# A hybrid encoder on one Trainium2 core: the heads of the odd layer's mixer placed between half blocks of its two projections

## Chip, cores and metric

The kernel runs on one core of one Trainium2 chip. The metric is device time of one execution in microseconds (us); the median of several runs is compared. Five engines work side by side, each through its own list of instructions in order, and meet at semaphores: PE (TensorE, matrix products; PEld is its weight load), DVE (VectorE), ACT (ScalarE), POOL (GpSimd) and SP (SyncE, which here only issues transfers).

## What is computed

Two post-norm layers over 256 tokens of width 1024. The change touches one stage alone, the mixer of the odd layer (differential attention) with the norm behind it:

```python
def diff_attention(q, k, v, lam, lambda_init, subln_w):
    # q, k: (B, 2H, S, hd) rotary-encoded; v: (B, H, S, 2hd); H = 8, hd = 64
    def one_block(qblk):
        scores = jnp.einsum('bhqd,bhkd->bhqk', qblk, k).astype(F32) * (hd ** -0.5)
        p = jax.nn.softmax(scores, axis=-1).reshape(bsz, h, 2, C_Q_BLOCK, s)
        a = (p[:, :, 0] - lam * p[:, :, 1]).astype(v.dtype)
        return jnp.einsum('bhqk,bhkd->bhqd', a, v)
    ...
    return rms_norm(out, subln_w) * (1.0 - lambda_init)

def odd_mixer(x, w_in, lam_params, subln_w, w_out, cos, sin, lambda_init):
    q, k, v = jnp.split(x @ w_in, 3, axis=-1)          # w_in: 1024 x 3072
    q = apply_rope(heads(q, 2 * C_HEADS, C_HEAD_DIM), cos, sin)
    k = apply_rope(heads(k, 2 * C_HEADS, C_HEAD_DIM), cos, sin)
    ...
    o = diff_attention(q, k, v, lam, lambda_init, subln_w)
    return merge_heads(o) @ w_out                      # w_out: 1024 x 1024
# x = layer_norm(alpha * x + odd_mixer(x)); then a top-2-of-8 mixture of experts
```

## The kernel before

**Products.** Every float32 product is made of three in a faster form: a weight tile is rounded to `whi` by ACT (`split_hi`, L279), the rest `wlo = raw - whi` is made by DVE (`split_lo`, L286), and PE adds `hi*hi + hi*lo + lo*hi` (L305 to L307). The 256 tokens are two token tiles `t`. A block is 512 columns of a weight matrix; it is worked on as four weight tiles `j` of two 128-row chunks each, so a tile is 12 products and a block 48. There are four `whi`/`wlo` buffers, one for each `j`: ACT may round tile `j` of the next block only when PE has used tile `j` of this one (semaphore `tile_used`), DVE follows ACT (`hi_done`), PE follows DVE (`lo_done`).

**Odd mixer, in order.** The input projection is six blocks (q, k, v, two each), written to PSUM banks 0, 1 and 2, 3 in turn and copied out to `proj2` by ACT (token tile 0, L571) and DVE (token tile 1, L867). POOL rotates q and k in four steps (L479 to L482). PE transposes q behind the fifth block and k behind the sixth (L1499), ACT and DVE copy them to `qkT2`. Then the eight heads run one behind the other: PE `map_scores` (L1523), DVE `map_max` (L1055, L1057), ACT `map_exps` (L706), DVE `combine` (L1066 to L1070), PE `map_turn` (transposes, L1407), ACT `move_maps` (L714), PE `map_values` (L1539). Scores lie in banks 0 to 3, turned maps in 4 and 5, values of four heads in 6 and 7. Each half of the heads is normed (ACT squares, DVE sums, POOL the power -1/2, L452), the result is transposed (L1256) and split, and the output projection follows: one block of columns as four tiles, then the last block by token tile (L1271 to L1273) so that the norm of token tile 0 runs under token tile 1.

**What sets the order.** No scheduler: each engine's list is the order of the calls in its own function (`act`, `dve`, `pe`, `pool`, `sp`), written by hand, and an engine that waits for a semaphore holds all that stands behind it. SP loads raw weight tiles two groups ahead (`load_group`).

Of the kernel before, what the change touches and what calls it, by code (L numbers as in the profile page):

```python
# [23 lines left out]
P = 128  # L24
# [20 lines left out]
NB = 512  # L45
# [62 lines left out]
def trunk(nc, a, c, out):  # L108

    with ExitStack() as ctx:  # L110
# [131 lines left out]
        rope2_pool = sem("rope2_pool")  # L242
# [10 lines left out]
        rows_done, out_sent = sem("rows_done"), sem("out_sent")  # L253

# [67 lines left out]

        def up_src(w1, w3, b):
            return [w[:, 4 * j:4 * j + 4, bass.ds(b * NU, NU)] for w in (w1, w3) for j in range(2)]
# [20 lines left out]
        GATHER_AFTER = 2  # L345

# [30 lines left out]
        def _(sp):  # L377
# [15 lines left out]
            with sp.Fori(0, 3) as q:  # L393
                for par in range(2):
                    load_group(sp, Q_IN2 + q, par, G_SQ, sq_src(w_in2, 2 * q + par))
            for par in range(2):
                load_group(sp, Q_OUT2, par, G_SQ, sq_src(w_out2, par))
# [37 lines left out]
        def _(pool):  # L435
# [95 lines left out]
            for u, (col, t) in enumerate((col, t) for col in (0, D) for t in range(NT)):  # L531
                if t == 0:
                    pool.wait_ge(in_act, 10 + 2 * col // D)
                    pool.wait_ge(in_dve, 10 + 2 * col // D)
                if u:
                    pool.wait_ge(rope2_pool, 2 * u)
                rotate(proj2[:, t, col:col + D], t, rtP, rope2_pool)
            rms_heads(1, on2, sub[:, None, None, :].broadcast_to([P, NT, 4, 128]), proj2[:, :, 0:512])
            for t in range(NT):
                pool.wait_ge(r_ms, 3 + t)  # L540
                rsqrt(vec[:, 40 + 4 * t:44 + 4 * t], vec[:, 32 + 4 * t:36 + 4 * t], 1.0 / AD).then_inc(r_rs, 1)
# [9 lines left out]
        def _(act):  # L551
# [129 lines left out]
            with act.Fori(0, 2) as q:  # L681
                in_block(Q_IN2 + q, 0, proj2, q * 2 * NB, (Q_IN2 + q, 1))
                in_block(Q_IN2 + q, 1, proj2, q * 2 * NB + NB, (Q_IN2 + q + 1, 0))
            def queries_keys(half):

                for b in (0, 2):
                    act.wait_ge(bt_ps, 4 + 4 * half + b + 1)
                    k0 = 8 * half + 2 * b
                    nc.scalar.copy(qkT2[:, k0:k0 + 2, :].rearrange("p k s -> p (k s)"), psum[:, 4 + b, :]).then_inc(bt_act, 1)

            in_block(Q_IN2 + 2, 0, proj2, 4 * NB, (Q_IN2 + 2, 1))
            queries_keys(0)
            in_block(Q_IN2 + 2, 1, proj2, 5 * NB, (Q_OUT2, 0))
            queries_keys(1)


            act.wait_ge(lam_s, 1)
            nc.scalar.activation(vec[:, 90:92], vec[:, 88:90], ACT.Exp).then_inc(lam_x, 1)

            def map_exps(h):  # L700
                p = h % 2
                act.wait_ge(c_mx, h + 1)
                if h >= 2:
                    act.wait_ge(c_a, h - 1)
                for u in range(4):
                    nc.scalar.activation(eP[p][:, u // 2, u % 2, :], psum[:, 2 * p + u // 2, (u % 2) * S:(u % 2 + 1) * S],  # L706
                                         ACT.Exp, bias=vec[:, 16 + 4 * p + u:17 + 4 * p + u], scale=CD ** -0.5,
                                         accum_out=vec[:, 48 + 4 * p + u:49 + 4 * p + u]).then_inc(c_e, 1)

            def move_maps(h):  # L710
                act.wait_ge(c_tp, h + 1)
                if h >= 2:
                    act.wait_ge(c_av, h - 1)
                nc.scalar.copy(aT[h % 2][:].rearrange("p s t -> p (s t)"), psum[:, 4 + h % 2, :]).then_inc(c_te, 1)  # L714

            map_exps(0)
            map_exps(1)
            for h in range(CH):
                move_maps(h)
                if h + 2 < CH:  # L720
                    map_exps(h + 2)
                if h == 4:
                    keep_square(sq2, on2, c_av, 4)
            act.wait_ge(c_av, 8)
            act.wait_ge(heads_out, 2)
            for t in range(NT):
                nc.scalar.activation(sq2[:, t], psum[:, 6 + t, :].rearrange("p (h c) -> p h c", h=4), ACT.Square).then_inc(r_sq, 1)
            transposed_hi(4)
            split_hi(act, Q_OUT2, 1, G_SQ)
# [79 lines left out]
        def _(dve):  # L809
# [218 lines left out]
            with dve.Fori(0, 2) as q:  # L1028
                in_block(Q_IN2 + q, 0, proj2, q * 2 * NB, (Q_IN2 + q, 1))
                in_block(Q_IN2 + q, 1, proj2, q * 2 * NB + NB, (Q_IN2 + q + 1, 0))  # L1030

            dve.wait_ge(lm_in, 16)
            lam4 = lamv[:].rearrange("p (a b) c -> p a b c", b=2)
            link(nc.vector.tensor_tensor(lam4[:, :, 0, :], lam4[:, :, 0, :], lam4[:, :, 1, :], ALU.mult))
            nc.vector.tensor_reduce(vec[:, 88:90], lam4[:, :, 0, :], AX_X, ALU.add).then_inc(lam_s, 1)
            dve.wait_ge(sub_in, 16)
            link(nc.vector.tensor_scalar(sub[:], sub[:], 1.0 - LAMBDA_INIT, None, ALU.mult))
            def queries_keys(half):
                for b in (1, 3):
                    dve.wait_ge(bt_ps, 4 + 4 * half + b + 1)  # L1040
                    k0 = 8 * half + 2 * b
                    nc.vector.tensor_copy(qkT2[:, k0:k0 + 2, :].rearrange("p k s -> p (k s)"), psum[:, 4 + b, :]).then_inc(bt_dve, 1)

            in_block(Q_IN2 + 2, 0, proj2, 4 * NB, (Q_IN2 + 2, 1))
            queries_keys(0)
            in_block(Q_IN2 + 2, 1, proj2, 5 * NB, (Q_OUT2, 0))
            queries_keys(1)
            dve.wait_ge(lam_x, 1)
            link(nc.vector.tensor_tensor(vec[:, 92:93], vec[:, 91:92], vec[:, 90:91], ALU.subtract))
            link(nc.vector.tensor_scalar(vec[:, 92:93], vec[:, 92:93], -LAMBDA_INIT, None, ALU.add))  # L1050

            def map_max(h):
# [3 lines left out]
                                             psum[:, 2 * p:2 * p + 2, :].rearrange("p m (t s) -> p (m t) s", t=2), AX_X, ALU.max))  # L1056
# [3 lines left out]
            def combine(h):  # L1060
# [5 lines left out]
                link(nc.vector.reciprocal(vec[:, 64 + 4 * p:68 + 4 * p], vec[:, 48 + 4 * p:52 + 4 * p]))  # L1066
                link(nc.vector.tensor_scalar(vec[:, 80 + 2 * p:82 + 2 * p], vec[:, 66 + 4 * p:68 + 4 * p], vec[:, 92:93], None, ALU.mult))
                for t in range(NT):
                    link(nc.vector.tensor_scalar(eP[p][:, 1, t, :], eP[p][:, 1, t, :], vec[:, 80 + 2 * p + t:81 + 2 * p + t], None, ALU.mult))
                    ins = nc.vector.scalar_tensor_tensor(aP[p][:, t, :], eP[p][:, 0, t, :], vec[:, 64 + 4 * p + t:65 + 4 * p + t],  # L1070
                                                         eP[p][:, 1, t, :], ALU.mult, ALU.add)
                ins.then_inc(c_a, 1)

            map_max(0)
            map_max(1)
            for h in range(CH):
                combine(h)
                if h + 2 < CH:
                    map_max(h + 2)
                if h == 5:  # L1080
                    sum_squares(1, sq2)
            dve.wait_ge(heads_out, 2)
            for t in range(NT):
                dve.wait_ge(r_sq, 3 + t)
                nc.vector.tensor_reduce(vec[:, 32 + 4 * t:36 + 4 * t], sq2[:, t], AX_X, ALU.add).then_inc(r_ms, 1)
            for t in range(NT):
                dve.wait_ge(r_rs, t + 1)
                link(nc.vector.tensor_tensor(on2[:, t], psum[:, 6 + t, :].rearrange("p (h c) -> p h c", h=4),
                                             vec[:, 40 + 4 * t:44 + 4 * t, None].broadcast_to([P, 4, 128]), ALU.mult))
                nc.vector.tensor_tensor(proj2[:, t, 512:1024].rearrange("p (h c) -> p h c", h=4), on2[:, t],  # L1090
                                        sub[:, None, :].broadcast_to([P, 4, 128]), ALU.mult).then_inc(mix_done, 1)
            transposed_lo(4)
            out_projection(2, Q_OUT2, (q_moe(0), 0, G_UP))
# [152 lines left out]
        def _(pe):  # L1246
# [243 lines left out]
            square_block(Q_IN2, 0, 0, turned=16)  # L1490
            square_block(Q_IN2, 1, 2)
            def queries_keys(half):
                for b in range(4):
                    if half:
                        pe.wait_ge(bt_dve if b % 2 else bt_act, 3 + b // 2)
# [199 lines left out]
```

## Time and profile before

| | us |
|---|---|
| median of 3 runs (lowest, highest) | 1432.34 (1428.77, 1434.25) |
| the profiled execution: first to last instruction (span) | 1432.0 |
| of it the stage of the change, first product of the input projection to last of the output projection | 143.1 (441.3 to 584.4) |

The page gives of the profiled execution its span alone, which is 0.3 us below the median; what lies around the span is not shown apart. A share of busy time says little here, since the kernel is a chain of stages; the stage is read through stretches of time, through the list of instructions with the idle time ahead of them, and through the clock granted to PE, which is 1.00 or 0.50 of full speed, or a mean of both in a stretch where it changes.

### The profile page before, as it was taken

To read this page: it belongs to the slowest core of one execution; us is meant where nothing else is said; L and a number is where in the kernel's file an instruction comes from. 1 tells how busy PE (TensorE), PEld (TensorE's weight loads), DVE (VectorE), ACT (ScalarE), POOL (GpSimd) and SP (SyncE) were. 2 spreads that over 40 slices of the span, in tenths; PEclk is the share of its full clock that TensorE was granted. 3 is DMA by queue.
4 is the path that set the end of the run, shared out by engine and by line. 5 is a ranking of instruction groups with operands and counts; after the bars stand their busy time and mean duration, and the time that the engine had idled before them with its cause. 6 is when DMAs were issued, how large, how long until landed. Compare 5 with 4: busy or idle time off the path is not lost.

```text
span 1432.0 us, 20794 instructions
## 1 busy us (share of the span) xinstructions
PE 1340.4 (94%) x7430; PEld 1221.9 (85%) x7430; DVE 1095.1 (76%) x1056; ACT 841.0 (59%) x884; POOL 117.3 (8%) x91
## 2 busy tenths in 40 slices
PE   6997898999898976799999999999999999999995
PEld 5887787999686865699899899898998998998994
DVE  4777646444455995669889889989989888898987
ACT  3555333433333463267768767768667677687772
POOL 1044201000001922100000000000000000000001
PEclk9998878999998997799999999999999999999998
DMA  9552025665345531769999999999999999999980
GB/s 331 184 191 68 1 87 175 183 198 188 118 118 178 166 125 25 240 237 329 344 331 347 358 327 346 364 321 342 360 330 346 365 326 347 330 346 355 370 305 31
DMA packets 227056, 359.02 MB, mean 251 GB/s; under 512 B 8400, under 2 KB 155984, under 8 KB 226880
## 3 DMA queue, kind: packets, MB, share of 16 engines
q1 hardware_dynamic: 225344, 351.50, 71.9%
q0 software_dynamic: 1664, 6.88, 1.4%
q8 instruction: 30, 0.49, 0.2%
q14 instruction: 18, 0.15, 0.0%
HBM read 357.30 MB, written 1.05 MB: 250 GB/s over the span
## 4 chain that ended last, share of the span: by engine, by line
PE 86%; DVE 9%; issue 2%; ACT 1%; POOL 1%; DMA 1%; SPq 0%; DVEq 0%; ACTq 0%
PE psum L305 25%; PE psum L307 24%; PE psum L306 24%; DVE wlo L286 3%; PE psum L1583 2%; PE psum L1597 1%; PE psum L1423 1%; DMA raw<-in_ev_w_in 1%; DVE x L837 1%; PE psum L1256 1%; PE psum L1359 1%; PE psum L1339 1%; PE psum L1407 1%; PE psum L1273 1%; PE psum L1399 1%
## 5 line engine op out<-in xcount | busy, mean ns | idle before, releaser
L286 DVE TENSOR_TENSOR wlo<-raw,whi 128x1408 fp32r<-128x1408 f32 (+2 forms) x500 | 794.6, 1608 | 229.4 <-ACT whi L279 224.6
L279 ACT CAST whi<-raw 128x1408 fp32r<-128x1408 f32 (+2 forms) x500 | 661.6, 1328 | 343.5 <-PE psum L307 312.8
L305 PE MATMUL psum<-whi,xe_hi 128*128 128x352 f32 x1024 | 332.4, 325 | 1.3 <-DVE mv L1215 1.3
L307 PE MATMUL psum<-whi,xe_lo 128*128 128x352 f32 x1024 | 330.6, 323 | 0.0
L306 PE MATMUL psum<-wlo,xe_hi 128*128 128x352 f32 x1024 | 330.4, 323 | 0.0
L305 PEld LDWEIGHTS psum<-whi,xe_hi 128*128 128x128 f32 x1024 | 192.4, 188 | 2.0 <-issue 1.4
L305 PE MATMUL psum<-whi,xT_hi 128*128 128x352 f32 (+1 forms) x512 | 186.3, 364 | 8.3 <-DVE wlo L286 6.1
L306 PEld LDWEIGHTS psum<-wlo,xe_hi 128*128 128x128 f32 x1024 | 192.4, 188 | 0.6
L307 PEld LDWEIGHTS psum<-whi,xe_lo 128*128 128x128 f32 x1024 | 192.4, 188 | 0.0
L306 PE MATMUL psum<-wlo,xT_hi 128*128 128x352 f32 (+1 forms) x512 | 185.2, 362 | 0.0
L307 PE MATMUL psum<-whi,xT_lo 128*128 128x352 f32 (+1 forms) x512 | 184.7, 361 | 0.0
L305 PE MATMUL psum<-whi,hTe_hi 128*128 128x512 f32 x352 | 140.6, 399 | 0.0
L306 PE MATMUL psum<-wlo,hTe_hi 128*128 128x512 f32 x352 | 139.3, 396 | 0.0
L307 PE MATMUL psum<-whi,hTe_lo 128*128 128x512 f32 x352 | 139.2, 395 | 0.0
L305 PEld LDWEIGHTS psum<-whi,xT_hi 128*128 128x128 f32 x512 | 98.2, 192 | 20.7 <-issue 6.7
L307 PEld LDWEIGHTS psum<-whi,xT_lo 128*128 128x128 f32 x512 | 98.3, 192 | 10.6
L306 PEld LDWEIGHTS psum<-wlo,xT_hi 128*128 128x128 f32 x512 | 98.3, 192 | 10.1
L451 POOL TENSOR_SCALAR ln_rs<-mv 128x1 f32<-128x1 f32 x8 | 4.9, 612 | 1086.4 <-DVE mv L830 1086.1
L307 PEld LDWEIGHTS psum<-whi,hTe_lo 128*128 128x128 f32 x352 | 66.2, 188 | 15.9
L306 PEld LDWEIGHTS psum<-wlo,hTe_hi 128*128 128x128 f32 x352 | 66.2, 188 | 15.3
L305 PEld LDWEIGHTS psum<-whi,hTe_hi 128*128 128x128 f32 x352 | 66.2, 188 | 15.2
L762 ACT ACTIVATE silu_e<-psum 128x352 f32<-128x352 f32 x64 | 29.7, 464 | 37.6 <-PE psum L307 37.6
(244 smaller groups left out, 1305.3 us busy)
## 6 DMA issues: line engine op xcount, KB each, us to landing
raw<-in_od_w SPq DMA_DIRECT2D x256, 704.0 KB, 6.1
raw<-in_od_w SPq DMA_DIRECT2D x94, 768.0 KB, 6.2
raw<-in_ev_w SPq DMA_DIRECT2D x32, 704.0 KB, 4.2
raw<-in_ev_w_in SPq DMA_DIRECT2D x32, 512.0 KB, 5.4
raw<-in_od_w SPq DMA_DIRECT2D x30, 512.0 KB, 6.1
raw<-in_od_w_in SPq DMA_DIRECT2D x24, 512.0 KB, 3.8
raw<-in_ev_w SPq DMA_DIRECT2D x12, 768.0 KB, 4.5
raw<-in_ev_w_out SPq DMA_DIRECT2D x8, 512.0 KB, 4.4
```

What stands on the lines that cost most here:

```text
L279: nc.scalar.copy(whi[j][:, 0:kc * n], src[:, 0:kc * n]).then_inc(hi_done, 1)
L286: nc.vector.tensor_tensor(wlo[j][:, 0:kc * n], src[:, 0:kc * n], whi[j][:, 0:kc * n].bitcast(F32), ALU.subtract).then_inc(lo_done, 1)
L305: nc.tensor.matmul(ps, hi[:, k, t0:t0 + P], w_h, start=(k == first_k), stop=False)
L306: nc.tensor.matmul(ps, hi[:, k, t0:t0 + P], w_l, start=False, stop=False)
L307: last = nc.tensor.matmul(ps, lo[:, k, t0:t0 + P], w_h, start=False, stop=(k == last_k))
L762: nc.scalar.activation(silu_e[:, b % 2, :], psum[:, 2 * (b % 2), 0:NU], ACT.Silu).then_inc(m_silu, 1)
L837: ins = nc.vector.tensor_tensor(v, v, gains[:, 0, :], ALU.mult)
L1256: ins = nc.tensor.transpose(psum[:, 4 + 2 * t + kb, kk * P:(kk + 1) * P], src(4 * kb + kk, t), ident)
L1273: ins = nc.tensor.matmul(ps, lo[:, k, t * P:(t + 1) * P], w_h, start=False, stop=(k == last_k))
L1339: nc.tensor.matmul(dst, lf_hi[:, t, d, h * AD:(h + 1) * AD], m, start=True, stop=False)
L1359: ins = nc.tensor.matmul(dst, k_[:, ts * P:(ts + 1) * P], q_[:, tt * P:(tt + 1) * P], start=True, stop=True)
L1583: ins = nc.tensor.matmul(psum[:, 4 + k // 4, (k % 4) * P:(k % 4 + 1) * P], xn[:, t, k * P:(k + 1) * P], pick[:, t, :], start=(t == 0), sto ...
```

## The change

In the odd mixer alone:

- The blocks of the input projection come in the order q, k, v of heads 0 to 3, then q, k, v of heads 4 to 7 (`IN2_ORDER`). The third to sixth all stand in banks 2 and 3 (`IN2_BANK`), and each waits for the one before it to be copied out (`IN2_AFTER`).
- Rotary goes from POOL to DVE, one step for each of the four q and k blocks, over both token tiles.
- Heads 0 to 3 stand between half blocks of the fourth to sixth block of the input projection, heads 4 to 7 behind and between the halves of the first half of the output projection, which is now split by rows of its weights: the first half (chunks 0 to 3, both blocks of columns) needs heads 0 to 3 alone, the last half runs by token tile behind all heads.
- Scores and turned maps share banks (4, 5 and 0, 1), so `map_scores(h)` waits for `move_maps(h - 2)`.
- `combine` folds the first map's denominator into the norm behind it: it has two instructions less for each head. The norm is done for heads 0 to 3 and for heads 4 to 7, with DVE writing `proj2` directly.

Cut to its core (the lists of calls are shown by a line or two; their order is below):

```diff
+        IN2_ORDER = (0, 2, 4, 1, 3, 5)
+        IN2_BANK = (0, 2, 0, 2, 2, 2)
+        IN2_AFTER = (None, None, 0, 1, 3, 4)
+        QK_BANK, MAP_BANK, MIX_BANK, OUT2_BANK = (4, 6, 4, 0), (4, 0), (6, 4), (2, 0)
...  # POOL
-            for u, (col, t) in enumerate((col, t) for col in (0, D) for t in range(NT)):
...
-                rotate(proj2[:, t, col:col + D], t, rtP, rope2_pool)
-            rms_heads(1, on2, sub[:, None, None, :].broadcast_to([P, NT, 4, 128]), proj2[:, :, 0:512])
+            for g in range(2):
+                pool.wait_ge(h_ms, g + 1)
+                rsqrt(hrs[:, g].rearrange("p t h -> p (t h)"), hms[:, g].rearrange("p t h -> p (t h)"), 1.0 / AD).then_inc(h_pw, 1)
...  # ACT
+            def evict(i):
+                act.wait_ge(tile_used, group_used(*in2_group(i)))
+                nc.scalar.copy(proj2[:, 0, IN2_ORDER[i] * NB:(IN2_ORDER[i] + 1) * NB], psum[:, IN2_BANK[i], :]).then_inc(in_act, 1)
...
+            split(3, 3)
             map_exps(0)
+            split(4, 0)
             map_exps(1)
...
+            split(4, 1)
+            move_maps(0)
+            split(4, 2)
+            evict(3)
...  # DVE
+            def rotate(i):
...
+                nc.vector.tensor_tensor(A, both, cos, ALU.mult)
+                link(nc.vector.tensor_tensor(B, both, sin, ALU.mult))
+                for t in range(NT):
+                    nc.vector.tensor_tensor(half[:, t, :, 0, :], Ah[:, t, :, 0, :], Bh[:, t, :, 1, :], ALU.subtract)
+                    ins = nc.vector.tensor_tensor(half[:, t, :, 1, :], Ah[:, t, :, 1, :], Bh[:, t, :, 0, :], ALU.add)
+                ins.then_inc(rope2_done, 1)
...
+            def combine(h):
...
+                link(nc.vector.reciprocal(rden[:, h, :], den[:, h, :]))
+                link(nc.vector.scalar_tensor_tensor(cmap[:, h, :], rden[:, h, 2:4], vec[:, 92:93], den[:, h, 0:2], ALU.mult, ALU.mult))
+                for t in range(NT):
+                    ins = nc.vector.scalar_tensor_tensor(aP[p][:, t, :], eP[p][:, 1, t, :], cmap[:, h, t:t + 1],
+                                                         eP[p][:, 0, t, :], ALU.mult, ALU.add)
...
+            def normal_heads(g):
+                dve.wait_ge(h_pw, g + 1)
...
+                        ins = nc.vector.scalar_tensor_tensor(proj2[:, t, col:col + 128], psum[:, 6 + t, h * 128:h * 128 + 128],
+                                                             hrs[:, g, t, h:h + 1], sub[:], ALU.mult, ALU.mult)
+                    ins.then_inc(mix_done, 1)
...  # PE
+            def in2_tiles(i, *js):
+
+                if js[0] == 0 and IN2_AFTER[i] is not None:
+                    pe.wait_ge(in_act, 8 + IN2_AFTER[i] + 1)
+                    pe.wait_ge(in_dve, 8 + IN2_AFTER[i] + 1)
...
             def map_scores(h):
...
                 if h >= 2:
-                    pe.wait_ge(c_e, 4 * (h - 1))
...
+                    pe.wait_ge(c_te, h - 1)
...
+            in2_tiles(3, 2, 3)
+            map_turn(0)
+            in2_tiles(4, 0, 1)
+            map_values(0)
+            map_turn(1)
+            map_scores(2)
+            in2_tiles(4, 2, 3)
```

In the text below a block `i` of the input projection is counted 0 to 5 in its new order, `(i, j)` is its weight tile `j`, blocks 6 and 7 are the first and the last half of the output projection, `split(i, j)` is the rounding of a weight tile on ACT and its rest on DVE, `evict(i)` the copy of a block out of PSUM.

The new lists at the three places that the prediction speaks of:

**ACT, from the exponentials of head 0 to the copy of block 3.** `whi` is a rounded weight tile, `eP` the exponentials of a head, `aT` its turned maps, `proj` the copy of a block. Before, where the heads begin:

```order
L279 CAST whi_60<-raw_52 128x1024 [waits tile_used,raw_full3]
L689 COPY qkT_105<-psum 128x512 [waits bt_ps] x2
L698 ACT_TABLE_LOAD
L698 ACTIVATE vec<-vec 128x2 [waits lam_s]
L706 ACTIVATE eP_106,vec<-psum,vec 128x256 [waits c_mx]
L706 ACTIVATE eP_106,vec<-psum,vec 128x256 x3
L706 ACTIVATE eP_107,vec<-psum,vec 128x256 [waits c_mx]
L706 ACTIVATE eP_107,vec<-psum,vec 128x256 x3
L714 COPY aT_110<-psum 128x512 [waits c_tp]
```

and of the changed kernel:

```order
L709 ACTIVATE eP_106,den<-psum,vec 128x256 [waits c_mx]
L709 ACTIVATE eP_106,den<-psum,vec 128x256 x3
L284 CAST whi_57<-raw_49 128x1024 [waits tile_used,raw_full0]
L709 ACTIVATE eP_107,den<-psum,vec 128x256 [waits c_mx]
L709 ACTIVATE eP_107,den<-psum,vec 128x256 x3
L284 CAST whi_58<-raw_50 128x1024 [waits tile_used,raw_full1]
L717 COPY aT_110<-psum 128x512 [waits c_tp]
L284 CAST whi_59<-raw_51 128x1024 [waits tile_used,raw_full2]
L692 COPY proj_104<-psum 128x512 [waits tile_used]
```

All six blocks were copied out ahead of the first exponential before; now the copy of block 3 stands behind two heads' exponentials, three roundings and a copy of turned maps that waits for PE.

**DVE, from the maxima of head 4 to the rest of the normed heads.** `vec` takes maxima, `hrs` the factors of the norm, `xT_lo` the rest of the turned normed heads. Before, the same work on head 2 and behind:

```order
L1055 TENSOR_REDUCE vec<-psum 128x4 [waits c_s]
L1057 TENSOR_SCALAR vec<-vec 128x4 [waits dve_link]
L1066 RECIPROCAL vec<-vec 128x4 [waits c_tp,c_e]
L1067 TENSOR_SCALAR vec<-vec 128x2 [waits dve_link]
L1069 TENSOR_SCALAR eP_106<-eP_106,vec 128x256 [waits dve_link]
L1070 SCALAR_TENSOR_TENSOR aP_108<-eP_106,vec 128x256 [waits dve_link]
```

and of the changed kernel:

```order
L1117 TENSOR_REDUCE vec<-psum 128x4 [waits c_s]
L1119 TENSOR_SCALAR vec<-vec 128x4 [waits dve_link]
L1145 TENSOR_TENSOR hrs<-hrs,rden 128x8 [waits h_pw]
L1149 SCALAR_TENSOR_TENSOR proj_104<-psum,hrs,sub 128x128 [waits dve_link]
L1149 SCALAR_TENSOR_TENSOR proj_104<-psum,hrs,sub 128x128 x7
L291 TENSOR_TENSOR wlo_63<-raw_51,whi_59 128x1024 [waits hi_done]
L1117 TENSOR_REDUCE vec<-psum 128x4 [waits c_s]
L1119 TENSOR_SCALAR vec<-vec 128x4 [waits dve_link]
L1087 COPY proj_104<-psum 128x512 [waits tile_used]
L291 TENSOR_TENSOR wlo_64<-raw_52,whi_60 128x1024 [waits hi_done]
L1156 TENSOR_TENSOR xT_lo<-psum,xT_hi 128x4x128 [waits t_hi] x2
```

The norm of heads 0 to 3, the rests of two weight tiles and the copy of block 5 stand now between the maxima of heads 4 and 5 and behind them.

**PE, heads 4 to 7.** The pieces of the heads in the changed kernel behind the first quarter of the output projection (before, `map_scores(h + 2)` stood ahead of `map_turn(h)` and waited for the exponentials, `c_e`):

```order
L1675 MATMUL psum<-qkT_105 128x256 [waits c_te,bt_dve,bt_act]
L1675 MATMUL psum<-qkT_105 128x256 x3
L1700 MATMUL psum<-proj_104,aT_111 128x128 [waits c_te]
L1700 MATMUL psum<-proj_104,aT_111 128x128 x3
L1675 MATMUL psum<-qkT_105 128x256 [waits c_te,bt_dve,bt_act]
L1675 MATMUL psum<-qkT_105 128x256 x3
L1683 MATMUL psum<-small,aP_108 128x128 [waits c_a]
L1683 MATMUL psum<-small,aP_108 128x128 x3
```

These are scores of head 6, values of 5, scores of 7, maps of 6 turned; each waits for another engine.

## Rows read from the trace of the kernel before

**Rows 1.** Busy us and clock by stretch of the stage; share and rate of transfers last.

```profile
core 0: us, PE busy (x) PEld busy (x) DVE busy (x) ACT busy (x) POOL busy (x), PEclk, DMA share, GB/s
441.30:584.40 143.10, 122.38 (x592) 100.21 (x592) 111.25 (x131) 64.80 (x124) 51.04 (x27) 0.90 0.43 133
441.30:513.10 71.80, 71.27 (x320) 59.11 (x320) 59.87 (x39) 29.94 (x35) 41.46 (x16) 0.97 0.62 195
513.10:562.50 49.40, 29.22 (x176) 23.16 (x176) 39.49 (x79) 26.76 (x83) 8.50 (x8) 0.76 0.12 43
```

**Rows 2.** PE instructions in time: start, us, operation, count, [idle before, releaser].

```profile
441.29 0.80 PE L305 MATMUL psum<-whi,xT_hi 128*128 128x512 f32 x1 [0.55 <-DVE xT_lo L820]
...
446.51 0.40 PE L306 MATMUL psum<-wlo,xT_hi 128*128 128x512 f32 x1
...
510.66 1.91 PE L1499 MATMUL psum<-small,proj 128*128 128x128 f32 x16
...
519.14 2.08 PE L1523 MATMUL psum<-qkT 64*128 64x256 f32 x8 [3.97 <-ACT eP L706]
...
524.79 0.66 PE L1407 MATMUL psum<-small,aP 128*128 128x128 f32 x4 [0.36 <-DVE aP L1070]
525.29 1.06 PE L1539 MATMUL psum<-proj,aT 128*128 128x128 f32 x8
526.28 1.13 PE L1523 MATMUL psum<-qkT 64*128 64x256 f32 x8
```

**Rows 3.** PE instructions in time, behind the heads.

```profile
549.38 1.12 PE L1407 MATMUL psum<-small,aP 128*128 128x128 f32 x4 [4.24 <-DVE aP L1070]
...
558.31 3.65 PE L1256 MATMUL psum<-small,proj 128*128 128x128 f32 x16 [4.41 <-DVE proj L1090]
562.51 0.50 PE L305 MATMUL psum<-whi,xT_hi 128*128 128x512 f32 x1 [0.55 <-DVE xT_lo L820]
...
584.18 0.39 PE L1273 MATMUL psum<-whi,xT_lo 128*128 128x512 f32 x1
```

**Rows 4.** DVE instructions in time.

```profile
450.32 1.23 DVE L286 TENSOR_TENSOR wlo<-raw,whi 128x1024 fp32r<-128x1024 f32 x1 [1.54 <-ACT whi L279]
...
467.21 10.60 DVE L286 TENSOR_TENSOR wlo<-raw,whi 128x1024 fp32r<-128x1024 f32 x4 [0.86 <-ACT whi L279]
...
515.70 1.23 DVE L1055 TENSOR_REDUCE vec<-psum 128x4 f32<-128x1024 f32 x1
...
517.03 1.22 DVE L1055 TENSOR_REDUCE vec<-psum 128x4 f32<-128x1024 f32 x1
...
519.12 0.18 DVE L1066 RECIPROCAL vec<-vec 128x4 f32<-128x4 f32 x1 [0.67 <-ACT eP L706]
...
519.99 0.48 DVE L1070 SCALAR_TENSOR_TENSOR aP<-eP,vec 128x256 f32<-128x256 f32 x1
...
558.80 0.69 DVE L1090 TENSOR_TENSOR proj<-proj,sub 128x512 f32<-128x512 f32 x1
```

**Rows 5.** ACT instructions in time.

```profile
454.78 0.59 ACT L571 COPY proj<-psum 128x512 f32 x1 [1.77 <-PE psum L307]
...
462.84 1.05 ACT L279 CAST whi<-raw 128x1024 fp32r<-128x1024 f32 x1 [1.67 <-PE psum L307]
465.65 0.59 ACT L571 COPY proj<-psum 128x512 f32 x1 [1.76 <-PE psum L307]
...
517.16 0.47 ACT L706 ACTIVATE eP<-psum,vec 128x256 f32<-128x256 f32 x1 [2.28 <-DVE vec L1057]
...
518.97 0.48 ACT L706 ACTIVATE eP<-psum,vec 128x256 f32<-128x256 f32 x1
```

**Rows 6.** POOL instructions in time.

```profile
541.80 1.67 POOL L452 TENSOR_TENSOR vec<-vec,neg_half 128x8 f32<-128x8 f32 x1
```

**Rows 7.** Busy us and clock in stretches of 2 us (columns as in Rows 1).

```profile
518.00:520.00 2.00, 0.86 (x4) 0.77 (x6) 1.19 (x6) 2.00 (x11) 0.00 (x0) 0.50 0.62 232
...
562.00:564.00 2.00, 1.49 (x6) 1.24 (x7) 1.15 (x2) 0.58 (x1) 0.00 (x0) 1.00 0.04 8
```

More of the change, by code:

```diff
@@ L716, in _ @@
+            evict(1)
+            split(2, 3)
+            split(3, 0)
+            move_turned(0)
+            split(3, 1, 2)
+            evict(2)
+            move_turned(1)
+            split(3, 3)
             map_exps(0)
+            split(4, 0)
             map_exps(1)
[L718 to L729, printed above, removed]
+            split(4, 1)
+            move_maps(0)
+            split(4, 2)
+            evict(3)
+            split(4, 3)
+            move_maps(1)
+            split(5, 0)
+            map_exps(2)
+            split(5, 1)
@@ new lines, in _ @@
+            move_maps(2)
+            split(5, 2)
+            map_exps(3)
+            evict(4)
+            split(5, 3)
+            split(6, 0)
+            move_maps(3)
+            split(6, 1)
+            move_turned(2)
+            squares(0)
+            split(6, 2)
+            move_turned(3)
+            map_exps(4)
+            evict(5)
+            split(6, 3)
+            mixed_hi(0)
+            map_exps(5)
+            split(7, 0)
+            move_maps(4)
+            split(7, 1)
@@ L1074, in _ @@
+            link(nc.vector.tensor_tensor(vec[:, 92:93], vec[:, 91:92], vec[:, 90:91], ALU.subtract))
+            link(nc.vector.tensor_scalar(vec[:, 92:93], vec[:, 92:93], -LAMBDA_INIT, None, ALU.add))
+            split(2, 2)
+            evict(1)
+            split(2, 3)
+            rotate(1)
+            split(3, 0)
+            move_turned(0)
+            split(3, 1, 2)
+            evict(2)
+            move_turned(1)
+            split(3, 3)
             map_max(0)
             map_max(1)
[L1076 to L1081, printed above, removed]
@@ new lines, in _ @@
+            split(6, 0)
+            move_turned(2)
+            split(6, 1)
+            mean_squares(0)
+            move_turned(3)
+            map_max(4)
+            normal_heads(0)
+            split(6, 2)
+            map_max(5)
+            evict(5)
+            split(6, 3)
+            mixed_lo(0)
+            combine(4)
+            split(7, 0)
+            combine(5)
+            split(7, 1)
+            map_max(6)
+            map_max(7)
+            combine(6)
+            combine(7)
@@ new lines, in _ @@
+            mean_squares(1)
+            split(7, 2)
+            normal_heads(1)
+            split(7, 3)
+            mixed_lo(1)
+            for t in range(NT):
+                for half in range(2):
+                    if t == 0:
+                        dve.wait_ge(quarter_done, half + 1)
+                    else:
+                        dve.wait_ge(tile_used, 2 * GT * Q_OUT2 + GT + 2 * half + 2)
+                    residual(OUT2_BANK[half], half, t)
+                mean_var(t)
+                if t == NT - 1:
+                    split_lo(dve, q_moe(0), 0, G_UP, js=(0,))
+                normalize(2, t)
@@ L1552, in _ @@
[L1552 to L1555 removed]
+            in2_tiles(3, 2, 3)
[5 more added lines that the diff above has]
+            in2_tiles(4, 2, 3)
+            map_values(1)
+            map_turn(2)
```

325 lines of the change are left out of this document (218 added, 107 removed).

## Prediction

> **What bounds the kernel now.** Read first the stretches of time [rows 1]. The stage takes 143.1 us, and PE is busy for 122.4 of them. In the input projection (441.3 to 513.1) PE is busy for 71.3 of 71.8 us although its clock starts low; in the heads and the norm behind them (513.1 to 562.5) for 29.2 of 49.4, at a mean clock of 0.76. So PE bounds the projections, and the chain PE, DVE, ACT, DVE, PE, ACT, PE of the heads bounds the rest. Read next what PE would need if it never waited. A block goes from copy to copy in 10.87 us [rows 5], six are 65.2; the output projection runs from 562.51 to 584.4, 21.9 [rows 3]; turning q and k is twice 1.91, 3.8 [rows 2]; a head is 0.50 us of turning (524.79 to 525.29), 0.99 of values and about as much of scores [rows 2], 19.8 for eight; turning the normed heads at full clock another 1.9; and the first 13 products of block 0 take 5.2 us where full clock gives 2.95, 2.2 more [rows 2]. That is 114.8 us. The other 28.3 us are idle time and low clock, and no order of the same work can gain more.
>
> DVE looks overloaded and is not what is waited for: beside POOL's rotary four weight rests take 10.60 us where one alone takes 1.23 [rows 4], yet PE stays busy in that stretch. Freeing DVE there gains nothing by itself.
>
> **The change, part by part.** PE's work stays 114.8 us; what changes is who waits where. I walk through the three lists in the new order, with durations from rows: a rounding on ACT 1.05, a copy 0.59, exponentials of a head 1.81 until ACT is free (517.16 to 518.97) and 1.95 until the last sum is out [rows 5]; on DVE a weight rest 1.23, maxima 1.33 for a head (515.70 to 517.03), and `combine` 0.48 for two small steps (519.12 to 519.60, where the removed step began) and two steps of 0.48, overlapped, 1.35 [rows 4]. Rotary on DVE is not in the trace. Its two steps of 1024 elements are priced as a weight rest; its four of 256 lie on the line through 1.23 (1024) and 0.69 (512) [rows 4], 0.42 each, 0.33 back to back; 3.8 us for a block, between 2.4 (small steps free) and 4.3 (each at the 0.48 of the combining step of 256). The norm's eight steps of 128 elements lie between 0.18 (a step of 4, at 519.12) and that 0.48; I take 0.27, nearer the first since they follow back to back, and 2.4 us for four heads (1.6 to 4.0). POOL's power over eight columns was 1.67 [rows 6]; with its multiplication and the hand-overs 1.95.
>
> *What costs nothing.* The table load and the small exponential for lambda move up on ACT into block 1, where ACT idles 1.7 us ahead of every rounding [rows 5]; without that idle they would be 1.5 us on the path. SP issues as many transfers of the same size, two groups ahead as now, and POOL keeps two powers, with no transfer queued behind its rotary that could come earlier or later.
>
> *Blocks 0 to 3.* Block 0 ends at 454.65 and block 1 at 465.55, as now [rows 5]. Rotary of q and k ends at 461.3 and 472.2, before PE asks for it at 471.0 and 477.4, so it is hidden by block 2 (3 us of cover; gone, PE would wait). Half of block 3 ends at 483.8, scores of heads 0 and 1 at 485.8, the other half at 491.2. No wait so far.
>
> *Block 4.* Blocks 3, 4 and 5 stand in the same two banks, so PE may begin block 4 only when ACT and DVE have copied block 3. On ACT that copy stands behind exponentials 0 (486.5 to 488.3), a rounding, exponentials 1 (to 491.1), a rounding and the turned maps of head 0. Head 0 is combined at 491.9 and turned at 492.6; ACT moves the maps (493.2), rounds a tile, copies block 3 at 494.7. DVE, behind `combine(1)` and a rest, at 496.5. PE is free at 491.2 and has only the turning of head 0, 0.6 us, to do until then: 4.7 us of wait.
>
> *Block 5.* The same once more, with a round trip more: maxima of head 2 wait for a rest that waits for ACT, so head 2 is combined 2.5 us after PE has asked; then scores 3, maxima 3 (1.45), exponentials 3 (1.95) and the copy of block 4 (0.59) stand in a row before block 5 may begin, 4.1 us.
>
> *Ahead of the output projection's first quarter.* DVE has, from the scores of head 4 on, maxima 4 (1.4), the norm of heads 0 to 3 (2.4), a rest, maxima 5, the copy of block 5, a rest and two rests of the turned heads: 9.3 us without a gap. PE has 1 us of scores and 1 of transposes beside it: 7.5 us of wait.
>
> *Heads 4 to 7.* Scores now wait for the turned maps two heads before, since they share banks. In order: values 4 wait 0.8, values 5 4.2 (ACT has put exponentials 6 ahead of the maps of head 5, and these need scores 6, a rest and maxima 6), the turning of head 6 2.9, the end of heads 6 and 7 1.6. Sum 9.5.
>
> *Ahead of the last half.* From the last values on: squares 1.1, sums 1.6, POOL 1.95, norm 2.4, transposes, rounding and rests about 3, 10 in all; the third quarter of the output projection covers 5.5 and the transposes 1.1: 3.5 of wait.
>
> The waits sum to 4.7 + 2.5 + 4.1 + 7.5 + 9.5 + 3.5 = 31.8 us, against 28.3 now, which hold the low clock too. At the end both halves of token tile 0 are normed on DVE while PE has 5.4 us of products left, and the residual of token tile 1 starts some 0.8 us later behind it. At full clock the stage is thus 114.8 + 31.8 + 0.8 = 147.4 against 143.1: 4.3 us longer.
>
> *The clock.* After 4.0 us of idle ahead of 519.14 the granted clock was 0.50, that is 1.2 of 2.4 GHz [rows 2, 7], and scores took 2.08 for eight parts in place of 1.13, a turning 1.12 in place of 0.66 [rows 2, 3]. The new waits of 4 us and more stand ahead of block 4, block 5, the first quarter, and the third quarter's dense products follow the sparse heads: four starts at 2.2 us [rows 2] are 8.8; heads 5 to 7 at half clock add about 4 (six pieces at 0.46 to 0.95). Not all of it stands on the path, since slower PE pieces eat some of the waits; I take 10 of 12.8, bounds 0 and 13.
>
> *A rule weighed.* The 16 transposes from 558.31 to 561.96 ran at half clock (3.65 us), and the products behind them started at 1.00 [rows 3, 7]; so here transposes did bring the clock back. The Trainium skill, "TensorE: Matmul & The Clock Gate", Part 4: PE-mode transpose, says that transposes do not count as activity in the same way; by that the last half, which has only transposes ahead of it, would start low and the sum be 2.2 us more, an estimate. The trace does not agree, and I leave it out.
>
> **Sum.** Against the profiled execution of 1432.0 us: 1432.0 + 4.3 + 10 = 1446.3, say 1446. That span is 0.3 us below the median, so no correction is made. Stages ahead are untouched, and those behind only start later: the experts' first tiles are in their buffers either way.
>
> **The rivals.**
>
> *PE runs through.* If ACT and DVE run ahead of their lists so far that the copies of blocks 3 and 4 are done when PE asks, and the heads' round trips lie under half blocks (5.4 us each), only the end chain is left: 1432.0 - 143.1 + 114.8 + 3.5 + 0.8 = 1408. It decides at block 4: the copy of block 3 must end by 492.6, where the walk has 496.5. For it: DVE loses POOL's contention, which the first row shows to be more than half of its time there. Against it: the lists are strict, and the exponentials cannot begin before the scores at 484.8. Chance 0.14, cases between included.
>
> *The clock holds.* The same walk, but PE's short pieces between the waits keep the clock at 1.00: 1436.3, within 0.5%. For it: with a gap of 0.36 us the head at 524.79 ran at full price [rows 2]. Against it: behind the gap of 3.97 us the one at 519.14 did not. Chance 0.22.
>
> *Everything cold and DVE dearer.* All 12.8 us of clock, 2.2 at the last half, and rotary and norm at their upper prices (some 3 us on the path): 1454. Chance 0.12.
>
> **How the numbers follow.** The forecast, 1446 with its own spread of 1440 to 1450, has 0.52. Faster or slower by over 0.5% (7.2 us) is about what can be told from no change here. Slower: 0.52 + 0.12 = 0.64; the same: 0.22; faster: 0.14. The range leaves out the first rival and the outer part of the third: 1431 to 1456.
>
> **What would show it.** In the changed profile: PE idle ahead of block 4's first product, released by DVE's or ACT's copy of block 3 (4 us), the same ahead of block 5, about 7 us ahead of the first product of the output projection released by the rest of the turned heads on DVE, and the clock at 0.50 in the 2 us behind each. Weight rests on DVE should all be near 1.2 us. If PE is busy without a gap from block 3 to block 5, the walk is wrong at its first step and the first rival holds. If the gaps are there but products behind them come at 0.23 us, the second does.

## Result, and the profile after

| | before | after |
|---|---|---|
| median, us (lowest, highest) | 1430.55 (1428.31, 1434.25) | 1444.86 (1444.33, 1447.11) |
| ratio of after to before, 95% interval | | 1.0097 [1.0078, 1.0115] |
| profiled execution, span | 1432.0 | 1442.8 |
| stage of the change | 143.1 (441.3 to 584.4) | 157.9 (437.6 to 595.5) |
| of it PE idle / PE busy | 20.7 / 122.4 | 28.3 / 129.6 |

The change makes the kernel 14.3 us slower, by the medians of runs beside each other on one chip. The profiled spans differ by only 10.8, because in the execution profiled of after the part ahead of the stage, which the change doesn't touch, happened to be 3.7 us shorter; so stages are compared by their length, counted from the first product of block 0.

These are stretches of after: blocks 0 to 3 with the wait ahead of block 4; blocks 4 and 5 with heads 0 to 3 and the wait ahead of the first quarter; the first half of the output projection with heads 4 to 7; the last half; and the whole stage, which answers to [rows 1].

```profile
core 0: us, PE busy (x) PEld busy (x) DVE busy (x) ACT busy (x) POOL busy (x), PEclk, DMA share, GB/s
437.60:492.50 54.90, 50.66 (x228) 41.04 (x228) 39.30 (x54) 25.08 (x42) 0.00 (x0) 0.94 0.58 183
492.50:544.00 51.50, 39.30 (x196) 31.38 (x196) 33.29 (x56) 21.12 (x51) 1.86 (x2) 0.86 0.33 104
544.00:584.40 40.40, 28.55 (x120) 22.21 (x120) 17.35 (x39) 12.43 (x28) 1.84 (x2) 0.74 0.24 72
584.40:595.50 11.10, 11.07 (x48) 8.94 (x48) 5.47 (x8) 3.87 (x3) 1.12 (x3) 1.00 0.20 63
437.60:595.50 157.90, 129.57 (x592) 103.56 (x592) 95.42 (x155) 62.51 (x124) 4.83 (x7) 0.87 0.38 121
```

PE issues the same 592 pieces as before. It is idle 157.9 - 129.6 = 28.3 us, 7.6 more than before, and busy 7.2 us longer with the same work, at a mean clock of 0.87 where it was 0.90. DVE lost 16 us of busy time with POOL's rotary gone, and the stage got longer all the same, as it should if DVE's load was not what PE waited for.

Where PE waits is in its list in time (idle time ahead and its releaser in brackets), rows that answer to [rows 2, 3]; the first is a piece without a wait, eight transposes at full clock:

```profile
467.12 1.03 PE L1659 MATMUL psum<-small,proj 128*128 128x128 f32 x8
...
487.99 0.66 PE L1683 MATMUL psum<-small,aP 128*128 128x128 f32 x4 [0.39 <-DVE aP L1131]
492.53 0.76 PE L310 MATMUL psum<-whi,xT_hi 128*128 128x512 f32 x1 [3.89 <-issue]
...
511.23 0.66 PE L1683 MATMUL psum<-small,aP 128*128 128x128 f32 x4 [2.01 <-DVE aP L1131]
511.81 1.14 PE L1675 MATMUL psum<-qkT 64*128 64x256 f32 x8
...
516.91 0.50 PE L310 MATMUL psum<-whi,xT_hi 128*128 128x512 f32 x1 [3.97 <-ACT proj L692]
...
537.64 2.15 PE L1712 MATMUL psum<-small,proj 128*128 128x128 f32 x8 [1.90 <-DVE proj L1149]
544.06 0.79 PE L310 MATMUL psum<-whi,xT_hi 128*128 128x512 f32 x1 [4.27 <-DVE xT_lo L1156]
...
559.45 2.07 PE L1700 MATMUL psum<-proj,aT 128*128 128x128 f32 x8 [3.97 <-ACT aT L717]
...
566.32 1.12 PE L1683 MATMUL psum<-small,aP 128*128 128x128 f32 x4 [2.79 <-DVE aP L1131]
...
571.71 2.08 PE L1700 MATMUL psum<-proj,aT 128*128 128x128 f32 x8 [0.67 <-ACT aT L717]
...
584.42 0.50 PE L1739 MATMUL psum<-whi,xT_hi 128*128 128x512 f32 x1 [1.67 <-DVE xT_lo L1156]
```

In order: head 0 turned, then 3.89 us ahead of block 4; head 2 turned behind 2.01; block 5 behind 3.97, released by ACT's copy of block 4; the normed heads turned behind 1.90 and the first quarter of the output projection behind 4.27 more; values of head 5 behind 3.97, released by ACT's copy of its maps; and so on to the last half.

The row for block 4 says only "issue"; the copies say more. ACT's list in time: the first exponentials of head 0, the maps of head 0, the copies of block 3 and block 4 (L692), the last exponentials of head 6 and behind them the maps of head 5 (L717). Below it is DVE's copy of block 3:

```profile
482.55 0.47 ACT L709 ACTIVATE eP<-psum,vec 128x256 f32<-128x256 f32 x1 [6.86 <-DVE vec L1119]
...
488.68 0.58 ACT L717 COPY aT<-psum 128x512 f32<-128x512 f32 x1 [0.50 <-PE psum L1683]
...
490.11 0.59 ACT L692 COPY proj<-psum 128x512 f32<-128x512 f32 x1
...
516.26 0.59 ACT L692 COPY proj<-psum 128x512 f32<-128x512 f32 x1
...
558.35 0.48 ACT L709 ACTIVATE eP<-psum,vec 128x256 f32<-128x256 f32 x1
...
558.80 0.59 ACT L717 COPY aT<-psum 128x512 f32<-128x512 f32 x1
```

```profile
491.75 0.68 DVE L1087 COPY proj<-psum 128x512 f32<-128x512 f32 x1
```

ACT's copy of block 3 ends at 490.70 and DVE's at 492.43, and PE starts block 4 at 492.53. None of these copies waits for its own data: no idle time stands ahead of them. They come late since their engine comes to them late, and PE needs them because blocks 3 to 5 share two banks; no run tries other banks. PE starts block 5 0.06 us after the copy at 516.26 ends, and the values of head 5 0.06 us after the one at 558.80.

### The profile page after: what moved, and what is told of

Same layout as the page of the kernel before. It is cut to its first block, busy times and chain, and to the rows that moved or that the text cites. A ratio compares the mean times of both kernels' runs of the same rounds, so it can differ in the third digit from the quotient of the medians.

```text
span 1442.8 us, 20686 instructions
## 1 busy us (share of the span) xinstructions
PE 1343.3 (93%) x7430; PEld 1221.6 (85%) x7430; DVE 1079.3 (75%) x1081; ACT 838.2 (58%) x884; POOL 70.9 (5%) x71
## 4 chain that ended last, share of the span: by engine, by line
PE 89%; DVE 6%; ACT 2%; issue 1%; DMA 1%; POOL 1%; SPq 0%; DVEq 0%; ACTq 0%
PE psum L310 25%; PE psum L312 25%; PE psum L311 25%; PE psum L1818 2%; PE psum L1832 1%; DVE wlo L291 1%; DMA raw<-in_ev_w_in 1%; PE psum L1569 1%; PE psum L1700 1%; DVE x L893 1%; PE psum L1505 1%; PE psum L1485 1%; ACT whi L284 1%; DVE vec L1117 1%; PE psum L1545 1%
## 5 line engine op out<-in xcount | busy, mean ns | idle before, releaser
L291 DVE TENSOR_TENSOR wlo<-raw,whi 128x1408 fp32r<-128x1408 f32 (+2 forms) x500 | 775.8, 1570 | 237.5 <-ACT whi L284 233.2
L310 PE MATMUL psum<-whi,xT_hi 128*128 128x352 f32 (+1 forms) x512 | 190.2, 371 | 20.2 <-DVE wlo L291 5.7
L310 PEld LDWEIGHTS psum<-whi,xT_hi 128*128 128x128 f32 x512 | 100.0, 195 | 34.1 <-issue 11.1
```

The costliest lines, as they stand in the source:

```text
L291: nc.vector.tensor_tensor(wlo[j][:, 0:kc * n], src[:, 0:kc * n], whi[j][:, 0:kc * n].bitcast(F32), ALU.subtract).then_inc(lo_done, 1)
L310: nc.tensor.matmul(ps, hi[:, k, t0:t0 + P], w_h, start=(k == first_k), stop=False)
```

## Experiments

All six start from the changed kernel. Each time stands with its ratio to the kernel before, which ran on the same chip; on that scale after is 1.0097. Stage lengths are from the profiles.

### The copies of blocks 3 and 4 earlier

The theory: the waits ahead of blocks 4 and 5 are not the price of interleaving but of two calls' place in two lists.

```diff
 # ACT
             map_exps(1)
+            evict(3)
             split(4, 1)
             move_maps(0)
             split(4, 2)
-            evict(3)
...
             split(5, 1)
+            evict(4)
             move_maps(2)
...
             map_exps(3)
-            evict(4)
 # DVE
             combine(0)
+            evict(3)
             split(4, 1)
...
-            evict(3)
...
             combine(2)
+            evict(4)
             map_max(3)
             split(5, 2)
-            evict(4)
```

> The changed kernel with four calls moved: ACT copies block 3 right behind the exponentials of head 1 and block 4 ahead of the moved maps of head 2, DVE copies them behind the combining of heads 0 and 2. Nothing else is changed. My theory (PE waits ahead of blocks 4 and 5 because the copies of the blocks before stand late in the lists of ACT and DVE, and the clock falls in these waits): PE goes from the turning of head 0 straight into block 4 and from scores 3 straight into block 5; 3.9 + 4.0 us of wait go, and with them some 3.5 us of products at half clock; 1 to 2 us come back ahead of the turning of head 3, whose combining stands behind the rotary. 1445 becomes 1435 (1432 to 1438). Rival (the wait is for DVE's and ACT's work itself, whatever the order): the wait moves to the next piece of a head, 1443 to 1447.

Measured: 1436.68 us (1436.25 to 1440.35), ratio 1.0041 [1.0025, 1.0057]: 8.0 us less than after by the ratios, inside the theory's range. The stage is 148.2 us in place of 157.9. Its rows for PE, from the turning of head 0 to that of head 3:

```profile
490.20 0.66 PE L1683 MATMUL psum<-small,aP 128*128 128x128 f32 x4 [0.39 <-DVE aP L1131]
490.84 0.47 PE L310 MATMUL psum<-whi,xT_hi 128*128 128x512 f32 x1
...
507.85 0.66 PE L1683 MATMUL psum<-small,aP 128*128 128x128 f32 x4 [2.33 <-DVE aP L1131]
...
517.23 0.66 PE L1683 MATMUL psum<-small,aP 128*128 128x128 f32 x4 [1.10 <-DVE aP L1131]
```

Block 4 follows the turning without a gap and at full clock (0.47 for the first product where after has 0.76). Both waits for copies are gone; 1.10 us comes back ahead of head 3, and the wait ahead of head 2 is 2.33 us in place of 2.01.

### Rotary left out

The rotary steps are left out here (q and k are used as projected), so DVE has 4 x 3.7 us less to do in the stage.

```diff
-                nc.vector.tensor_tensor(A, both, cos, ALU.mult)
-                link(nc.vector.tensor_tensor(B, both, sin, ALU.mult))
-                for t in range(NT):
...
+                ins = nc.vector.tensor_copy(rtP[:, 0, 0:1], rope[:, 0, 0, 0:1])
                 ins.then_inc(rope2_done, 1)
```

> The changed kernel without the rotary: each of the four rotary steps of DVE is one copy of one column, so q and k are not rotated; 4 x 3.7 us of DVE work are left out. My theory (rotary lies under the blocks and releases nobody late): no change, 1444 (1442 to 1446). Rival (DVE is now the engine that bounds the stage, and moving 15 us of rotary to it made the kernel slower): up to 15 us faster, 1430 to 1438.

Measured: 1446.52 us (1444.82 to 1448.75), ratio 1.0103 [1.0081, 1.0125]: no gain, not even the 2 us that the theory granted; the time lies 0.5 us above its range, and the interval overlaps that of after. PE's waits ahead of block 4 and block 5 are the same to 0.01 us:

```profile
496.49 0.77 PE L310 MATMUL psum<-whi,xT_hi 128*128 128x512 f32 x1 [3.90 <-issue]
...
520.93 0.50 PE L310 MATMUL psum<-whi,xT_hi 128*128 128x512 f32 x1 [3.97 <-ACT proj L692]
```

The stage is 157.9 us as in after, with DVE busy for 81.5 in place of 95.4. Rotary on DVE costs nothing in this order of the lists, and that it was moved to DVE is no cause of the loss.

### PE kept busy in two waits

Products that nobody reads fill the waits ahead of blocks 4 and 5, to tell the price of the clock from that of the waits. Everything that the kernel returns is computed as before.

```diff
             map_turn(0)
+            fill(14, 512, 0)
             in2_tiles(4, 0, 1)
...
             map_scores(3)
+            fill(28, 256, 256)
             in2_tiles(5, 0, 1)
```

> The changed kernel with products that nobody reads put into two of PE's waits: 14 of 512 columns ahead of block 4 (3.2 us) and 28 of 256 ahead of block 5 (3.3 us), each less than the wait there (3.9 and 4.0). The waits themselves stay. My theory (behind a wait of 4 us products start at half clock and that costs about 2 us each time on the path): the first halves of blocks 4 and 5 take 5.5 us in place of 7.6 and 7.2, and 1445 becomes 1441 (1440 to 1443). Rival (the clock is no cause, the later waits take up what it costs): 1445, or more by what the added products delay.

Measured: 1443.6 us (1442.89 to 1446.38), ratio 1.0085 [1.0066, 1.0105]: above the theory's range and below the rival's time, and the interval overlaps that of after, so as a time it settles nothing. The trace does. Block 4's first half runs at full clock and takes 5.5 us in place of 7.6, 2.0 less. Block 5's takes 5.6 in place of 7.2, but scores 3 ahead of it come at half clock and take 2.08 in place of 1.14, so that only 0.6 is gained there. Counted from the start of the stage (438.42), the values of head 2 come 3.4 us earlier than in after; 0.75 of that is there before any added product runs, since block 0 started a little faster in this execution. All of it is given back behind: the first quarter takes 0.8 us longer, and the last half, which starts at half clock, as it didn't in after, 2.4:

```profile
509.26 0.71 PE L1683 MATMUL psum<-small,aP 128*128 128x128 f32 x4 [2.02 <-DVE aP L1131]
509.90 2.08 PE L1675 MATMUL psum<-qkT 64*128 64x256 f32 x8
...
582.85 0.80 PE L1739 MATMUL psum<-whi,xT_hi 128*128 128x512 f32 x1 [1.68 <-DVE xT_lo L1156]
```

The stage is 158.0 us. So a start at half clock cost 2.0 us at block 4, near the 2.2 of the sum, and in this run nothing of what was saved was left at the end.

### The norm ahead of the maxima

Ahead of the first quarter DVE does the norm of heads 0 to 3, and ACT and DVE the rounding of the turned heads, before the maxima and exponentials of heads 4 and 5.

```diff
 # ACT
-            map_exps(4)
             evict(5)
...
             mixed_hi(0)
+            map_exps(4)
 # DVE
-            map_max(4)
-            normal_heads(0)
             split(6, 2)
-            map_max(5)
+            normal_heads(0)
...
             mixed_lo(0)
+            map_max(4)
+            map_max(5)
```

> The changed kernel with the order around the first quarter of the output projection changed: on DVE the norm of heads 0 to 3, the copy of block 5 and the rests of the last weight tile and of the turned heads come ahead of the maxima of heads 4 and 5; on ACT the copy of block 5, the rounding and the turned heads ahead of the exponentials of head 4. My theory (9.3 us of DVE work stand in a row between the scores of head 4 and the first quarter, two thirds of which could run before or need not run before): the first product of the output projection starts 5 to 6 us earlier, heads 4 and 5 hide under it, 1445 becomes 1438 (1436 to 1441). Rival (heads 4 to 7 are one serial chain, and maxima 3 us later cost at its end what the first quarter gains): 1443 to 1446.

Measured: 1438.31 us (1438.1 to 1441.06), ratio 1.0056 [1.0034, 1.0078], 5.9 us less than after by the ratios, inside the theory's range. The stage is 151.0 us. DVE's row with the rest of the turned heads and PE's row with the first quarter behind it:

```profile
537.33 1.29 DVE L1156 TENSOR_TENSOR xT_lo<-psum,xT_hi 128x512 fp32r<-128x512 f32 x2
```

```profile
538.67 0.50 PE L310 MATMUL psum<-whi,xT_hi 128*128 128x512 f32 x1 [1.56 <-DVE xT_lo L1156]
```

The wait is 1.56 us and not 4.27, the 1.90 us ahead of the transposes is gone too, and the quarter runs at full clock (5.6 us in place of 7.5).

### The maps of head 5 ahead of the exponentials of head 6

```diff
 # ACT
-            map_exps(6)
             move_maps(5)
+            map_exps(6)
```

> Everything is computed; only the order of two calls on ScalarE is changed: the maps of head 5 are copied to SBUF ahead of the exponentials of head 6, not behind them. Theory (the waits of heads 4 to 7 come from copies that stand in ScalarE's list behind an exponential which itself waits): values 5 loses its wait of 3.97 us, the softmax of head 6 turns about 1 us later than the products then want it, and the clock stays at 1.00 through heads 5 to 7, where each head now costs some 2 us more than at full clock: 1446 becomes 1437 to 1439 us, a ratio to before of 1.004 to 1.006. Rival (softmax and maps form one chain of VectorE, ScalarE and TensorE that takes the same time in either order): the wait moves to the turning of head 6 and the values of head 6, and 1443 us or more is left, a ratio of 1.009 or more.

Measured: 1442.32 us (1437.41 to 1444.08), ratio 1.006 [1.004, 1.008], by the ratios 5.3 us less than after. The ratio is the upper end of the theory's range and its interval leaves out the rival's 1.009; the time itself is 3 us above the theory's 1437 to 1439, and the four runs lie 6.7 us apart, so it is the trace that carries this run. PE's rows from the values of head 5 on:

```profile
559.18 1.05 PE L1700 MATMUL psum<-proj,aT 128*128 128x128 f32 x7
...
564.20 0.66 PE L1683 MATMUL psum<-small,aP 128*128 128x128 f32 x4 [2.79 <-DVE aP L1131]
...
580.01 0.80 PE L1739 MATMUL psum<-whi,xT_hi 128*128 128x512 f32 x1 [1.67 <-DVE xT_lo L1156]
```

Values 5 follow without a gap, and the wait ahead of head 6's turning is 2.79 us, as in after to the hundredth: it does not take over what was removed. From the start of the first quarter to the last half it is 32.2 us in place of 40.4, 8.1 gained. Again some is given back: the last half starts at half clock and takes 13.9 us in place of 11.1, and the stage is 153.2 us in place of 157.9.

### All of it

The three reorderings together; ACT also rounds two weight tiles of block 5, `split(5, 0)` and `split(5, 1)`, one call earlier each, and DVE does `combine(3)` ahead of `rotate(4)`.

```diff
 # ACT
-            move_maps(1)
             split(5, 0)
-            map_exps(2)
+            move_maps(1)
             split(5, 1)
+            map_exps(2)
+            evict(4)
             move_maps(2)
```

> Everything is computed; the reorderings of the three earlier runs are put together (copies of blocks 3 and 4 earlier, the norm and rounding ahead of the first quarter before the maxima of heads 4 and 5, the maps of head 5 ahead of the exponentials of head 6), and ScalarE also rounds the weights of block 5 ahead of the maps of head 1 and the exponentials of head 2. Theory (the change loses by waits on copies that stand too late in two in-order lists, and by the clock that falls in those waits, not by its interleaving): the gains add up, 9.6 us from blocks 4 and 5, 6.8 from the first quarter, 7 to 9 from heads 4 to 7, 2 to 4 from block 5's own weights, so 1446 becomes 1414 to 1424 us, a ratio to before of 0.988 to 0.995: faster than the kernel before. Rival (once the copies are early, VectorE's softmax chain is what TensorE waits for, and gains ahead are given back behind): no better than the best of the three alone less a few us, 1430 to 1435 us, a ratio of 1.000 to 1.003.

Measured: 1423.67 us (1420.26 to 1427.39), ratio 0.994 [0.9923, 0.9957]: 8.5 us faster than the kernel before, 22.5 faster than after by the ratios. That is within the theory's range, at its upper end. The single gains were 8.0, 5.9 and 5.3, together 19.2; within the intervals (some 2 to 3 us each) they add up, and the further calls moved in this run may have brought the rest. PE's rows at four places where after waited for 2.01, 4.27, 2.79 and 1.67 us (the turning of head 2, the first quarter, the turning of head 6, the last half), then a stretch and the whole stage:

```profile
506.05 0.66 PE L1683 MATMUL psum<-small,aP 128*128 128x128 f32 x4 [0.30 <-DVE aP L1131]
...
529.18 0.50 PE L310 MATMUL psum<-whi,xT_hi 128*128 128x512 f32 x1 [2.27 <-DVE xT_lo L1156]
...
545.28 0.66 PE L1683 MATMUL psum<-small,aP 128*128 128x128 f32 x4 [2.79 <-DVE aP L1131]
...
562.68 0.50 PE L1739 MATMUL psum<-whi,xT_hi 128*128 128x512 f32 x1 [1.67 <-DVE xT_lo L1156]
```

```profile
490.40:529.10 38.70, 35.48 (x200) 28.74 (x200) 34.28 (x60) 21.37 (x40) 1.86 (x2) 1.00 0.53 165
...
439.78:573.75 133.97, 122.47 (x592) 98.53 (x592) 94.93 (x155) 63.04 (x124) 4.81 (x7) 0.94 0.46 142
```

The waits of 3.97 us ahead of block 5 and the values of head 5 have no row any more, and the stretch from head 0's turning to the first quarter runs at a mean clock of 1.00, with PE busy for 35.5 of 38.7 us. The stage is 134.0 us, 9.2 less than before: PE is busy for 122.5 us, as before, and idle for 11.5 in place of 20.7. So with its lists put right the change pays; what lost was the order of the calls inside it, the copies and the norm above all. How much of the 8.5 us is due to the interleaving, and how much to the shorter `combine` and the moved rotary that came with it, no run tells apart.

## Why the prediction was right

It gave 1446 us, with a range of 1431 to 1456; measured were 1444.86. As a difference it gave 14.3 us, and 14.3 were measured; that they agree to the tenth is luck, since the interval is some 2.6 us wide on either side and, as below, errors cancel. Its base, too, was the span of one execution taken as a time; in the runs on record a time is some 1.8 us above its span (1444.66 and 1442.8). Step by step:

| term | predicted, us | measured, us |
|---|---|---|
| wait ahead of block 4 | 4.7 | 0.4 + 3.9 = 4.3 |
| turning of head 2 | 2.5 | 2.0 |
| wait ahead of block 5 | 4.1 | 4.0 |
| ahead of the first quarter | 7.5 | 1.9 + 4.3 = 6.2 |
| heads 4 to 7 (values 4, values 5, turning 6, end) | 0.8 + 4.2 + 2.9 + 1.6 = 9.5 | 0.7 + 4.0 + 2.8 + 1.3 = 8.8 |
| ahead of the last half | 3.5 | 1.1 + 0.3 + 1.7 = 3.0 |
| sum of waits | 31.8 | 28.3 |
| PE's work at full clock, with 2.2 for block 0's slow start | 114.8 | 114.5 + 2.2 = 116.7 |
| low clock | 10 (0 to 13) | 129.6 - 116.7 = 12.9 |
| stage | 156.6 | 157.9 |
| tail behind the stage | +0.8 | 8.1 - 7.5 = +0.6 |

**The walk held.** Each wait came where it was put, behind the call that was named, and each a little shorter than priced. Durations taken from neighbours held too: rotary on DVE was 3.74 us for a block (453.70 to 457.44; priced at 3.8), the norm's eight steps 2.16 (2.4), each weight rest 1.22. DVE's stretch ahead of the first quarter, with the norm in its midst, ran from 534.92 to 544.00, 9.1 us (9.3):

```profile
457.10 0.42 DVE L1106 TENSOR_TENSOR proj<-rtP 128x256 f32<-128x256 f32 x1
457.44 2.35 DVE L291 TENSOR_TENSOR wlo<-raw,whi 128x1024 fp32r<-128x1024 f32 x2
...
534.92 1.22 DVE L1117 TENSOR_REDUCE vec<-psum 128x4 f32<-128x1024 f32 x1 [3.13 <-PE psum L1675]
...
536.46 2.16 DVE L1149 SCALAR_TENSOR_TENSOR proj<-psum,hrs,sub 128x128 f32<-128x128 f32 x8
...
542.72 1.28 DVE L1156 TENSOR_TENSOR xT_lo<-psum,xT_hi 128x512 fp32r<-128x512 f32 x2
```

**Three terms were mis-sized, and nearly cancel.** The waits were 3.5 us less than predicted, the low clock 2.9 more, PE's work 1.9 more. The 114.5 of the table is PE's busy time times its granted clock, summed over stretches of half a microsecond.

The low clock cost 12.9 us, about the 12.8 that were priced before anything was taken off for overlap. The walk was made at full clock, so PE's slow pieces end later and eat into the waits behind them; the prediction said so, but took it off the clock term, and it comes off the waits. The eight transposes at 537.64 show it: they ran at half clock, 2.15 us where eight at 467.12 took 1.03, and this 1.1 is most of the 1.3 by which the wait ahead of the first quarter fell short. They were not among the pieces priced low. The others are block 4's first half (7.6 us where 24 products at 0.227 take 5.45), block 5's (7.2) and the first quarter (7.5), 2.1 + 1.7 + 2.0, the third quarter with 0.9 and heads 5 to 7 with 4.7 (four pieces of 2.07 or 2.08 where 1.1 is the full price, two turnings at 1.1 for 0.6): 12.5 of the 12.9. Not each slow stretch began at its gap: block 5's first product took 0.50 us, at full clock, and the clock fell only behind it, with PE busy again:

```profile
core 0: us, PE busy (x) PEld busy (x) DVE busy (x) ACT busy (x) POOL busy (x), PEclk, DMA share, GB/s
516.00:517.00 1.00, 0.09 (x1) 0.09 (x1) 0.25 (x2) 1.00 (x4) 0.00 (x0) 1.00 0.34 74
517.00:518.00 1.00, 1.00 (x4) 0.75 (x5) 1.00 (x1) 0.81 (x1) 0.00 (x0) 0.69 1.02 381
518.00:519.00 1.00, 1.00 (x4) 0.81 (x3) 1.00 (x2) 0.00 (x0) 0.00 (x0) 0.50 0.19 70
```

The work that the price lacked lies at least in part where one kind of piece follows another: the 24 products from 467.91 to 473.46, between two groups of transposes and at full clock, took 5.55 us and not 5.45. The rest of it is not told apart.

**The rivals.** That PE runs through was to be decided at block 4, and there the wait stood. That the clock holds is refuted by the rows: 0.76, 0.79, and scores of 2.08. In one place the clock did hold behind a wait, the 2.01 us at 511.23; that short pieces kept it up there, no run shows. Of the dearest case the low clock came nearly whole, but rotary and norm did not reach their upper prices and the last half started at full clock, so its 1454 was not reached.

**The rule weighed.** In after the last half started at full clock (0.50 for the first product) with only eight transposes and a wait of 1.67 us ahead of it, which bears out the choice to leave the rule out there. But the runs with PE kept busy and with the maps first show the same transposes, the same waits of 1.07, 0.31 and 1.67 us, and a start at half clock (0.80), with a last half 2.4 and 2.8 us longer. The Trainium skill, "TensorE: Matmul & The Clock Gate", Part 4: PE-mode transpose, has transposes not count as activity in the same way. Of the seven profiles with the changed lists two look like that and five don't, and no run here tells why.

## What to carry to other kernels

An in-order list makes a copy that frees a buffer as late as the slowest wait ahead of it: when work is interleaved by hand, put the copies and roundings that release another engine ahead of the exponentials or maxima that wait for something, on every engine that shares the release. Price an interleaving by walking all lists with durations from the trace, and judge it only with the lists put right: here the same interleaving was 14 us slower and, with a dozen calls moved, 8.5 faster. The gaps of some 4 us ahead of dense products cost 1.7 to 2.1 us more of low clock each here, the one ahead of the sparse heads 5 to 7 with the waits behind it 4.7, so that belongs in the price.

## What the runs showed of the hardware

- The granted clock behind a gap does not follow from the gap alone. Behind 2.01 us the scores at 511.81 in after took 1.14 us, at full clock; behind 2.02 us, at the same place of the program, with more products of PE ahead, they took 2.08, at half. The last half shows the same, 0.50 or 0.80 for its first product behind equal waits. At block 5 in after the clock was still at 1.00 behind 3.97 us and fell to 0.50 within the next 2 us, with PE busy.
- A clock saved in one place was in some runs lost in another: of the five runs that had PE at full clock for longer, two found it at half at the last half, which took 2.4 and 2.8 us longer there; the other three, the last run among them, did not.
- With POOL's rotary gone every weight rest on DVE in after took the time of a lone step: 31 at a mean of 1.22 us, where four beside POOL's rotary took 10.60 [rows 4].
